# Sliding-window values in more buffers, roots inside the attention loop, page loads on GpSimd's queue, row numbers made per layer

## The chip, the cores and the metric

The kernel runs on one core of a Trainium2 chip. The metric is the device time of one execution in microseconds (us). The kernel is written instruction by instruction: every engine has its own program, and the programs meet only in semaphores (`wait_ge` and `then_inc`). The engines are TensorE (PE in the profile; its weight loads are PEld), VectorE (DVE), ScalarE (ACT), GpSimd (POOL) and SyncE (SP), which here does nothing but issue transfers.

## The reference, cut to what matters

Two layers are computed for 512 prompt tokens and for 8 x 4 sample tokens that share the weights (544 columns in all, float32):

```python
x = x + 0.5 * SwiGLU_1(RMSNorm(x))
h = RMSNorm(x); z = h @ w_in          # split into heads A, B, C
A: o_a = rms_norm(gated_delta_rule(...)) * silu(a_z)
B: o_b = dilated sliding-window attention (window cache win_k, win_v: 2048 positions per sample)
C: o_c = differential attention over a paged cache (pool_k[page_table], pool_v[page_table]),
   then rms_norm(o_c, c_norm_w) * (1 - lam_init)
x = x + concat[o_a | o_b | o_c] @ w_out
x = x + 0.5 * SwiGLU_2(RMSNorm(x))
```

A final RMSNorm follows the second layer. The outputs are the normed activations and the new states and caches.

## The kernel before, in words

Activations lie transposed: `xT` (residual) and `hT` (normed or mixed) are 8 tiles of 128 features x 544 tokens. Before the layers there is a setup. SP loads constants, `x`, small vectors, the decay weights `all_ba` and, with 12 transfers, `page_of` (the number of the page for each row of a gather; lines 427 to 434). TensorE turns `x` into `xT`, DVE copies it from PSUM (line 1556) and signals `x_new`; ACT squares the tiles (line 1508), DVE adds the squares, copies the bias tables (line 1583), and then waits for `in_pages` and works out the row numbers `cache_rows` of both layers (lines 1585 to 1592). After that DVE enters the layer loop, copies the layer's vectors (2146 to 2157) and mixes the first FFN weights (line 1617). SP issues the first weights, into the tiles `keys_values_by_token` and `weight_slots`, behind all the loads of the setup and behind a wait on `x_new`.

Each layer has a first FFN (22 groups of seven products, each product of four matrix products, line 673), the input projection (line 785), the chunked delta rule, the attention, the output projection `w_out` (line 1191) and the second FFN.

The attention is one loop over 46 chunks n. In each step TensorE turns a chunk of keys (`turn_keys`, helper at line 639), ACT copies it to `kt` (helper at line 1251), TensorE multiplies it with the queries (line 1026), and a part of the prompt's attention is done (`prompt_step(n - 3)`: scores at line 1090, DVE's `prompt_logits` at 2044 and `prompt_max` at 2051, ACT's Exp at 1454, DVE's `prompt_weights` at 2059 to 2070, turned by TensorE, multiplied with the values at 1112). The prompt's units u = 8 to 15 take three steps each: part 0 and part 1 are the logits of the two maps, part 2 is the Exp and the weights. GpSimd gathers pages of keys and values four buffers ahead (lines 592 and 600).

After the loop TensorE multiplies the weights of the sliding window with its values (line 1177). These come in 16 transfers m = 0 to 15 of 512 or 384 KB, in eight buffers: four of the keys (`k_rows_in`, in the tile hidden_or_projected) and four of the values (`v_in`, in the tile arena). m = 0 to 7 fill them; m = 8 to 15 each wait until the product four before them is done (`v_free`, `CH_C + m - 7 + RING`). The first of the `w_out` slots is loaded between m = 11 and m = 12, the second behind m = 15. At the same time ACT takes the root of the sums of squares of head group A (`rn4`, line 1491, 128 x 2176) and DVE divides the four tiles of `hT` by it (`norm_a`, lines 2035 and 2037). Then the sums go out (`row_groups` at 1071, `turn_sums`, `heads_out` at 2028).

`w_out` then waits for `pv_out` (all heads written), multiplies six of eight tiles k for the outputs o = 0 and 1, with the sums of squares of head group C in between (`square_sums`, line 770), waits for `gdone` (DVE's reciprocals at line 1781 and products at 2178 on tiles 6 and 7), and does the rest. It has 8 outputs x 8 tiles x 2 halves of 272 columns; the trace shows each as two records, so 256 of them in a layer.

## Time and profile before

| what | value |
|---|---|
| time, median of 3 runs | 3308.28 us (3301.86 to 3313.04) |
| the profiled execution | 3307.32 us, its span 3305.6 us |
| mean granted TensorE clock | 0.941 of full speed |
| PE busy | 2995.1 us (91%) |
| DVE, ACT, POOL busy | 1525.8 us (46%), 666.2 us (20%), 172.0 us (5%) |
| moved by DMA | 301.07 MB, mean 91 GB/s |

The span is the time from the first to the last instruction in the trace. A line number is that of the kernel before; where a helper issues an instruction, it is the helper's line. In a row of the timeline the first number is the start in us, the second the length, and the bracket at its end is the idle time of the engine just before, with what ended it.

### The profile page before, as it was taken

The numbers are of one execution on the slowest core, as the hardware profiler recorded it, in microseconds if no ns is written. First come the engines' busy times: TensorE is split into PE (matmuls) and PEld (weight loads), VectorE is DVE, ScalarE is ACT, GpSimd is POOL, SyncE is SP. The second block draws the span as 40 slices with busy tenths as digits, with TensorE's granted clock in tenths as the row PEclk, the third lists the DMA queues.
The fourth block names the chain that finished last, engine by engine and source line by source line (L and its number), as shares of the span: only waits on it lengthen the run. The fifth ranks groups of instructions, "written<-read, shape, count | busy, mean of one in ns | idle before, by whom it ended". The sixth has DMA issues, their size and how long they took to land.

```text
span 3305.6 us, 45920 instructions
## 1 busy us (share of the span) xinstructions
PE 2995.1 (91%) x16542; PEld 2434.1 (74%) x16542; DVE 1525.8 (46%) x2818; ACT 666.2 (20%) x1261; POOL 172.0 (5%) x201
## 2 busy tenths in 40 slices
PE   4999999997788789999979999999878978899996
PEld 3888877877765468888768888788776655688885
DVE  4444445335554444445354453453455543544544
ACT  1111001223264211110011100122343541111000
POOL 2000000000032000000000000000002310000000
PEclk7999999998899889999989999999888988899998
DMA  6432122220068623222232312222104684233121
GB/s 150 116 83 81 57 84 60 67 80 0 29 193 239 182 77 89 76 75 59 71 104 76 88 49 83 69 68 63 55 0 137 204 231 121 64 82 83 52 80 62
DMA packets 365169, 301.07 MB, mean 91 GB/s; under 512 B 20946, under 2 KB 336556, under 8 KB 364850
## 3 DMA queue, kind: packets, MB, share of 16 engines
q1 hardware_dynamic: 340060, 213.88, 23.3%
q0 software_dynamic: 24960, 85.21, 8.2%
q8 instruction: 93, 1.52, 0.2%
q14 instruction: 56, 0.46, 0.0%
HBM read 287.20 MB, written 14.45 MB: 91 GB/s over the span
## 4 chain that ended last, share of the span: by engine, by line
PE 83%; DVE 6%; ACT 3%; DMA 2%; issue 2%; DVEq 1%; SPq 1%; ACTq 0%; POOL 0%; POOLq 0%
PE banks L673 30%; PE banks L729 17%; PE banks L785 13%; PE banks L696 5%; PE banks L1191 4%; PE banks L639 3%; PE banks L859 2%; PE banks L867 1%; PE banks L871 1%; DMA arena<-in_cache_win_v 1%; PE banks L1026 1%; PE banks L1090 1%; DVE normed_or_mixed L1606 1%; DMA arena<-in_cache_v,layer_cache_rows 1%; ACT weight_slots L1454 1%
## 5 line engine op out<-in xcount | busy, mean ns | idle before, releaser
L785 PE MATMUL banks<-normed_or_mixed,weight_slots 128*128 128x272 f32 x1792 | 418.3, 396 | 10.5 <-DVE normed_or_mixed L1606 10.5
L785 PEld LDWEIGHTS banks<-normed_or_mixed,weight_slots 128*128 128x128 f32 x1792 | 344.3, 192 | 82.8 <-DVE normed_or_mixed L1606 11.9
L673 PE MATMUL banks<-arena 128*128 128x272 f32 x1408 | 347.6, 402 | 15.4 <-DVE arena L1631 15.4
L673 PE MATMUL banks<-normed_or_mixed,arena 128*128 128x272 f32 x1408 | 337.1, 393 | 0.0
L673 PEld LDWEIGHTS banks<-arena 128*128 128x128 f32 x1408 | 274.6, 195 | 75.3 <-DVE arena L1631 17.7
L673 PEld LDWEIGHTS banks<-normed_or_mixed,arena 128*128 128x128 f32 x1408 | 268.1, 190 | 54.5
L1251 ACT ACTIVATE hidden_or_projected<-banks 128x1024 f32<-128x1024 f32 (+4 forms) x160 | 137.1, 864 | 226.9 <-PE banks L639 148.0
L729 PE MATMUL banks<-hidden_or_projected,keys_values_by_token 128*128 128x272 f32 x704 | 177.0, 393 | 0.0
L729 PE MATMUL banks<-hidden_or_projected,weight_slots 128*128 128x272 f32 x704 | 169.2, 393 | 0.0
L729 PE MATMUL banks<-arena,keys_values_by_token 128*128 128x272 f32 x704 | 169.2, 393 | 0.0
L639 PE MATMUL banks<-constants,hidden_or_projected 128*128 128x128 f32 (+2 forms) x880 | 133.3, 303 | 27.7 <-DMA hidden_or_projected<-in_x_sample 11.9
L729 PEld LDWEIGHTS banks<-hidden_or_projected,weight_slots 128*128 128x128 f32 x704 | 134.1, 190 | 27.3
L729 PEld LDWEIGHTS banks<-hidden_or_projected,keys_values_by_token 128*128 128x128 f32 x704 | 134.1, 190 | 27.3
L729 PEld LDWEIGHTS banks<-arena,keys_values_by_token 128*128 128x128 f32 x704 | 134.1, 190 | 27.3
L1650 DVE TENSOR_TENSOR arena<-arena,banks 128x272 f32<-128x272 f32 x88 | 38.6, 438 | 249.3 <-PE banks L673 249.3
L696 PE MATMUL banks<-normed_or_mixed,keys_values_by_token 128*128 128x272 f32 x384 | 103.0, 414 | 51.4 <-DVE normed_or_mixed L1606 51.4
L639 PEld LDWEIGHTS banks<-constants,hidden_or_projected 128*128 128x128 f32 (+2 forms) x880 | 111.5, 157 | 46.9 <-issue 24.5
L1191 PE MATMUL banks<-normed_or_mixed,weight_slots 128*128 128x272 f32 x512 | 127.8, 415 | 8.2 <-DVE normed_or_mixed L2178 6.3
L696 PEld LDWEIGHTS banks<-normed_or_mixed,keys_values_by_token 128*128 128x128 f32 x384 | 76.9, 202 | 71.1 <-DVE normed_or_mixed L1606 55.3
L1191 PEld LDWEIGHTS banks<-normed_or_mixed,weight_slots 128*128 128x128 f32 x512 | 103.3, 203 | 32.4 <-DVE normed_or_mixed L2178 7.2
L1788 DVE COPY hidden_or_projected<-banks 128x544 f32 x28 | 20.3, 725 | 222.3 <-PE banks L785 222.3
L1274 ACT ACTIVATE arena<-banks 128x272 f32<-128x272 f32 x88 | 35.0, 397 | 343.3 <-PE banks L696 343.1
(371 smaller groups left out, 4348.7 us busy)
## 6 DMA issues: line engine op xcount, KB each, us to landing
weight_slots<-in_w_down SPq DMA_DIRECT2D x128, 256.0 KB
weight_slots<-in_w_in SPq DMA_DIRECT2D x28, 1024.0 KB
keys_values_by_token<-in_w_gate SPq DMA_DIRECT2D x48, 512.0 KB, 5.0
keys_values_by_token<-in_w_up SPq DMA_DIRECT2D x48, 512.0 KB, 5.2
weight_slots<-in_w_gate SPq DMA_DIRECT2D x40, 512.0 KB, 4.9
weight_slots<-in_w_up SPq DMA_DIRECT2D x40, 512.0 KB, 5.1
hidden_or_projected<-in_cache_win_k SPq DMA_DIRECT2D x112, 128.0 KB, 4.3
weight_slots<-in_w_down SPq DMA_DIRECT2D x64, 192.0 KB
```

Source lines behind the costliest of these rows:

```text
L639: return pe.transpose(out, in_, ident[0:rows, 0:rows])
L673: mm = pe.matmul(ps[:, bank, 0:HALF], weights[:, k, :], acts[:, k, :], start=first and k == 0, stop=k == 3, skip_group_check=True)
L696: mm = pe.matmul(ps[:, c, 0:HALF], one[:, k, :], hT[:, k, left], start=k == 0, stop=k == 3, skip_group_check=True)
L729: mm = pe.matmul(ps[:, bank, 0:HALF], weights[:, 128 * k:128 * k + 128], acts[:, k, :], start=j == 0 and k == 0, stop=j == 2 and k == n - 1)
L785: mm = pe.matmul(half(bank + 2 * u, h), wslot[:, slot, at:at + 128], hT[:, k, h * HALF:(h + 1) * HALF], start=k == 0, stop=k == KD - 1)
L859: mm = pe.matmul(ps[:, 4 if a else 7, 128 * i:128 * i + 128], m["LK"][:, 2 * a + i, :], m["T"][:, 2 * a + i, :], start=True, stop=True)
L867: mm = pe.matmul(ps[:, 2 + a, 128 * i:128 * i + 128], m["U"][:, 2 * a + i, :], m["M"][:, 2 * a + i, :], start=True, stop=True)
L871: mm = pe.matmul(ps[:, 5 + a, 128 * i:128 * i + 128], m["M"][:, 2 * a + i, :], m["U"][:, 2 * a + i, :], start=True, stop=True)
L1191: mm = pe.matmul(half(2 * (o % 4), h), wslot[:, o // 2 % 2, at:at + 128], hT[:, k, h * HALF:(h + 1) * HALF], start=k == 0, stop=k == KD - 1)
L1251: return act.activation(out, in_, ACT.Copy, scale=scale)
L1274: act.activation(p_one[:, g, :], ps[:, 3 * g, 0:HALF], ACT.Copy).then_inc(s["one_done"], 1)
L1650: dve.tensor_tensor(x, one, a, ALU.add).then_inc(s["mix_out"], 1)
```

## The change: what it does

- **Setup.** The 2 loads of `all_ba` and the 12 of `page_of` go from SP's queue to GpSimd's, ahead of GpSimd's first wait, all on `in_pages`. `in_const` and `in_x` become one semaphore, `in_start`, and ACT and DVE wait for 6 loads on `in_lam` instead of 8.
- **Row numbers.** `cache_rows` and its setup are gone. DVE makes `lay_rows` in each layer, just before the projection, and copies `lay_ba` there.
- **Values.** m = 8 and 9 get the two halves of `kt` as buffers, and are issued when the last scores are done; m = 10 to 13 take the key buffers (waiting for products 0 to 3), m = 14 and 15 two value buffers (waiting for products 4 and 5). Both `w_out` loads are issued behind m = 15.
- **Group A.** ACT takes the root of `rn4` at n = 21 of the loop, and DVE does `norm_a` at n = 23, 26, 30 and 35.
- **Group C.** Its squares and roots follow `turn_sums(0, 2)`; `square_sums` is done by TensorE after sample b = 4 of the window's values, and the DVE part before the last `heads_out`.
- **w_out.** It starts when `gdone` is complete, with tiles 0 to 3, 6 and 7 of the outputs 0 and 1, then waits for `pv_out` and does tiles 4 and 5. The PSUM banks of the outputs are renumbered.

```diff
 # SP, setup
-            for l in range(DEPTH):
-                ld(all_ba[:, l], A["w_in"][l, :, BA_COL:BC_COL]..., "in_lam")
-            for pg in range(4):
-                ... sp.dma_start(page_of[...], src).then_inc(s["in_pages"], 16)     # 12 transfers
 # SP, values of the window
                     elif m < 8:
                         sp.wait_ge(s["v_free"], l * 48 + CH_C + m - 3)
+                    elif m < 10:
+                        sp.wait_ge(s["ks_mm"], l * CH_K + CH_K + m - 7)
                     else:
-                        sp.wait_ge(s["v_free"], l * 48 + CH_C + m - 7 + RING)
+                        sp.wait_ge(s["v_free"], l * 48 + CH_C + m - 9 + RING)
...
-                    if m == 11:
-                        sp.wait_ge(s["ppt_mm"], l * 16 + 16)
-                        load_wide(l, "w_out", 0, 0)
-                load_wide(l, "w_out", 256, 1)
+                sp.wait_ge(s["ppt_mm"], l * 16 + 16)
+                for slot in range(2):
+                    load_wide(l, "w_out", slot * 256, slot)
 # GpSimd, setup
+            for l in range(DEPTH):
+                st(all_ba[:, l], A["w_in"][l, :, BA_COL:BC_COL]..., "in_pages")
+            for pg in range(4):
+                ... gp.dma_start(page_of[...], src).then_inc(s["in_pages"], 16)     # 12 transfers
             gp.wait_ge(s["setup_ev"], 11)
 # TensorE, end of the attention and w_out
                     if b == 1:
                         turn_sums(0, 2)
+                    if b == 4:
+                        square_sums(l * 14 + 12, 0, C("blk64"), sq2, 6)
+                        square_sums(l * 14 + 12, 1, C("blk64"), sq2, 0)
+                pe.wait_ge(s["gsqrt"], l * 14 + 16)
                 row_groups(6, lambda i: pv_b[:, i, :], lambda i: i // 4, 3)
...
+                pe.wait_ge(s["gdone"], l * 14 + 16)
+                pe.wait_ge(s["w_loaded0"], (l * 33 + 19 + 1) * 32)
+                for o in range(2):
+                    part(o, (0, 1, 2, 3, 6, 7), False)
                 pe.wait_ge(s["pv_out"], l * 2 + 2)
-                pe.wait_ge(s["w_loaded0"], (l * 33 + 19 + 1) * 32)
-                part(0, range(6))
-                for u in range(2):
-                    square_sums(l * 14 + 12, u, C("blk64"), sq2, 4)
-                part(1, range(6))
-                pe.wait_ge(s["gdone"], l * 14 + 16)
                 for o in range(2):
-                    part(o, range(6, KD))
+                    part(o, (4, 5))
 # ACT, attention
+                    if n == 21:
+                        act.drain()
+                        act.activation(rn4[:, :, :], rn4[:, :, :], ACT.Sqrt, ...).then_inc(s["d_root"], 1)
...
-                act.activation(rn4[:, :, :], rn4[:, :, :], ACT.Sqrt, ...).then_inc(s["d_root"], 1)   # after the loop
...
                 copy(row_sums, ps[:, 2, :]).then_inc(s["pv_sb"], 1)
+                act.wait_ge(s["pv_out"], l * 2 + 1)
+                ... square_of(l * 14 + 12, u, hT[:, 6 + u, :], sq2)                # u = 0, 1
+                ... root_of(l * 14 + 12, u, rn4, 1.0 / 64, 6 - 6 * u)              # u = 0, 1
 # DVE
-            dve.wait_ge(s["in_pages"], 16 * 12)
-            ... row_f, cache_rows of both layers                                    # setup
...
+                    if n in (23, 26, 30, 35):
+                        norm_a((23, 26, 30, 35).index(n))
...
-                for i in range(2):
-                    norm_a(i)
                 dve.wait_ge(s["pv_mm"], l * 4 + 2)
                 heads_out(6, 2)
-                for i in range(2, 4):
-                    norm_a(i)
+                for u in range(2):
+                    inverse_root(l * 14 + 12, u, rn4)
+                    o = hT[:, 6 + u, :]
+                    stt(o, o, cnorm, rn4[:, u, :], ALU.mult, ALU.mult).then_inc(s["gdone"], 1)
                 dve.wait_ge(s["pv_mm"], l * 4 + 4)
                 heads_out(4, 3)
...
                 norm(l * 3 + 1, lay_norm[:, 8:16])
+                dve.wait_ge(s["in_pages"], 16 * 14)
+                ... lay_ba, row_f, lay_rows (5 short instructions, then layer_vecs)
                 project(l)
```

## Rows read from the trace of the kernel before

**Rows 1.** The page, chain that ended last, shares by engine.
```profile
PE 83%; DVE 6%; ACT 3%; DMA 2%; issue 2%; DVEq 1%; SPq 1%; ACTq 0%; POOL 0%; POOLq 0%
```

**Rows 2.** The chain in order of time, setup (start, length, what).
```profile
34.35 10.73 DMA page_of_row<-in_page_table
...
48.72 0.69 DVE arena L1617
```

**Rows 3.** The timeline, setup.
```profile
15.45 3.97 DVE L1556 COPY residual<-banks 128x1024 f32<-128x1024 f32 x4 [0.23 <-PE banks L639]
...
21.39 0.36 DVE L1561 TENSOR_TENSOR arena<-arena 128x64 f32<-128x64 f32 x2 [1.97 <-DMA ba_weights<-in_w_in]
...
29.89 2.80 DVE L1583 COPY prompt_bias<-banks 8x512 f32<-8x512 f32 x5
...
35.75 6.33 SPq L403 DMA_DIRECT2D keys_values_by_token<-in_w_gate  x2
```

**Rows 4.** Stretches, setup: PE, PEld, DVE, ACT, POOL busy; clock, DMA share, GB/s.
```profile
6.00:8.00 2.00, 0.00 (x0) 0.00 (x0) 0.00 (x0) 0.98 (x1) 0.00 (x0) 1.00 1.01 418
...
24.00:26.00 2.00, 1.72 (x4) 0.14 (x1) 1.77 (x3) 2.00 (x5) 0.00 (x0) 0.50 0.12 2
```

**Rows 5.** The page, transfers issued: count, size, median us to landing.
```profile
keys_values_by_token<-in_w_gate SPq DMA_DIRECT2D x48, 512.0 KB, 5.0
```

**Rows 6.** The timeline, ACT and DVE behind the loop, first layer.
```profile
1103.00 1.28 ACT L1491 ACT_TABLE_LOAD   x1
...
1104.30 2.11 ACT L1491 ACTIVATE keys_values_by_token<-keys_values_by_token,constants 128x2176 f32<-128x2176 f32 x1
1106.44 3.55 DVE L2035 RECIPROCAL keys_values_by_token<-keys_values_by_token 128x544 f32<-128x544 f32 x1 [2.89 <-ACT keys_values_by_token L1491]
...
1110.70 3.55 DVE L2035 RECIPROCAL keys_values_by_token<-keys_values_by_token 128x544 f32<-128x544 f32 x1
```

**Rows 7.** The timeline, DVE in the attention loop, first layer.
```profile
996.09 0.69 DVE L2044 SCALAR_TENSOR_TENSOR weight_slots<-banks,prompt_bias 128x512 f32<-128x512 f32 x1 [2.45 <-PE banks L1090]
...
1027.81 0.18 DVE L2059 RECIPROCAL arena<-arena 128x4 f32<-128x4 f32 x1 [2.80 <-ACT weight_slots L1454]
...
1049.92 0.69 DVE L2044 SCALAR_TENSOR_TENSOR weight_slots<-banks,prompt_bias 128x512 f32<-128x512 f32 x1 [3.52 <-PE banks L1090]
```

**Rows 8.** The timeline, PE in the attention loop, first layer.
```profile
993.09 0.43 PE L639 MATMUL banks<-constants,weight_slots 128*128 128x128 f32 x2 [0.41 <-DVE weight_slots L2070]
...
1030.64 1.97 PE L639 MATMUL banks<-constants,weight_slots 128*128 128x128 f32 x8 [4.26 <-DVE weight_slots L2070]
...
1038.00 1.09 PE L639 MATMUL banks<-constants,hidden_or_projected 128*128 128x128 f32 x8
```

**Rows 9.** The timeline, window values and start of w_out, first layer.
```profile
1110.68 2.10 SPq L403 DMA_DIRECT2D hidden_or_projected<-in_cache_win_v  x4
...
1116.27 1.07 PE L1177 MATMUL banks<-hidden_or_projected,arena 128*32 128x256 f32 x16
...
1130.78 1.08 PE L1177 MATMUL banks<-arena 96*32 96x256 f32 x8 [0.31 <-DMA arena<-in_cache_win_v]
...
1137.80 7.58 PE L1191 MATMUL banks<-normed_or_mixed,weight_slots 128*128 128x272 f32 x24 [0.96 <-DVE normed_or_mixed L2028]
...
1147.05 5.66 PE L1191 MATMUL banks<-normed_or_mixed,weight_slots 128*128 128x272 f32 x24
1147.08 3.55 DVE L1781 RECIPROCAL keys_values_by_token<-keys_values_by_token 128x544 f32<-128x544 f32 x1 [9.41 <-ACT keys_values_by_token L1318]
```

**Rows 10.** The chain in order of time, same place (start, length, what).
```profile
1116.50 14.23 DMA arena<-in_cache_win_v
...
1155.87 50.95 PE banks L1191 x208
```

**Rows 11.** Stretches, same place, columns as in rows 4.
```profile
1108.00:1110.00 2.00, 1.46 (x23) 0.47 (x18) 1.99 (x1) 1.31 (x4) 0.00 (x0) 1.00 0.05 18
...
1156.00:1158.00 2.00, 2.00 (x5) 1.53 (x6) 0.51 (x1) 0.00 (x0) 0.00 (x0) 0.50 0.00 0
```

More of the change, by code:

```diff
@@ L99, in constant_arrays @@
     put("eps", np.full((128, 1), EPS))
+    put("loff", np.tile(np.arange(DEPTH) * float(POOL_PAGES * PAGE // 4), (128, 1)))
     put("one", np.ones((128, 1)))
@@ L337, in unit_at, with b_home @@
             return 8 + (step - 16) // 3, (step - 16) % 3
+        def b_home(m):
+            if m < 4 or 10 <= m < 14:
+                return "keys", (m + (2 if m < 4 else 0)) % 4
+            return ("turned", m - 8) if m in (8, 9) else ("values", m % 4 if m < 8 else m - 14)
         def b_values(m):
-            return (k_rows_in[:, (m + 2) % 4], v_in[:, m % 4])[m // 4 % 2]
+            home, slot = b_home(m)
+            if home == "turned":
+                return kt[:, slot].rearrange("p a n -> p (a n)").rearrange("p (r c) -> p r c", r=4)
+            return k_rows_in[:, slot] if home == "keys" else v_in[:, slot]
         def b_name(m):
-            return f"bv_in{m % 4}" if m // 4 % 2 else f"bk_in{(m + 2) % 4}"
+            home, slot = b_home(m)
+            return {"keys": f"bk_in{slot}", "turned": "kt_in", "values": f"bv_in{slot}"}[home]
         def b_values_in(l, m):
-            if m // 4 % 2:
-                return s[f"bv_in{m % 4}"], (l * 2 + m // 8 + 1) * 16
-            slot = (m + 2) % 4
+            home, slot = b_home(m)
+            if home == "turned":
+                return s["kt_in"], (l + 1) * 32
+            if home == "values":
+                return s[f"bv_in{slot}"], (l * (2 if slot < 2 else 1) + (2 if m > 8 else 1)) * 16
             chunks = (CH_B + RING - 1 - slot) // RING
-            return s[f"bk_in{slot}"], l * (64 * chunks + 32) + 64 * chunks + 16 * (m // 8 + 1)
+            return s[f"bk_in{slot}"], l * (64 * chunks + 32) + 64 * chunks + (32 if m > 8 else 16)
         def b_keys_in(l, m):
@@ L1185, in w_out, with part @@
             def w_out(l):
-                def part(o, ks):
+                def part(o, ks, last=True):
                     for k in ks:
@@ L1476, in attention @@
                         copy(rn4[:, i, 0:SEQ], ps[:, 3, :]).then_inc(s["gsqrt"], 1)
+                    if n == 21:
+                        act.drain()
+                        act.activation(rn4[:, :, :], rn4[:, :, :], ACT.Sqrt, bias=eps, scale=1.0 / DK).then_inc(s["d_root"], 1)
                     if n in (17, 33):
@@ L1490, in attention @@
                     .then_inc(s["b_exp"], 1)
-                act.activation(rn4[:, :, :], rn4[:, :, :], ACT.Sqrt, bias=eps, scale=1.0 / DK).then_inc(s["d_root"], 1)
                 act.wait_ge(s["pt_mm"], l * 3 + 3)
@@ L1497, in attention @@
                 copy(row_sums, ps[:, 2, :]).then_inc(s["pv_sb"], 1)
+                act.wait_ge(s["pv_out"], l * 2 + 1)
+                alone(act)
+                for u in range(2):
+                    square_of(l * 14 + 12, u, hT[:, 6 + u, :], sq2)
+                for u in range(2):
+                    root_of(l * 14 + 12, u, rn4, 1.0 / 64, 6 - 6 * u)
                 act.wait_ge(s["v_free"], l * 48 + 40 + RING)
@@ L2164, in _ @@
                 norm(l * 3 + 1, lay_norm[:, 8:16])
+                dve.wait_ge(s["in_pages"], 16 * 14)
+                alone(dve)
+                cp(lay_ba[:, :, :], all_ba[:, ds(l, 1)].rearrange("p l k n -> p (l k) n"))
+                cp(row_f, page_of[:, :, :].rearrange("p a n -> p (a n)"))
+                dve.drain()
+                dve.tensor_scalar(row_f, row_f, float(PAGE // 4), C("p32"), ALU.mult, ALU.add)
+                dve.drain()
+                dve.tensor_scalar(lay_rows[:, :], row_f, C("loff")[:, ds(l, 1)], None, ALU.add).then_inc(s["layer_vecs"], 1)
                 project(l)
@@ L2174, in _ @@
                 attention(l)
-                for u in range(2):
-                    inverse_root(l * 14 + 12, u, rn4)
-                    o = hT[:, 6 + u, :]
-                    stt(o, o, cnorm, rn4[:, u, :], ALU.mult, ALU.mult).then_inc(s["gdone"], 1)
                 dve.drain()
@@ L2183, in _ @@
                     dve.wait_ge(s["out_done"], l * 8 + o + 1)
-                    dve.tensor_tensor(tok(xT[:, o, :]), tok(xT[:, o, :]), both(2 * (o % 4)), ALU.add).then_inc(s["x_out"], 1)
+                    dve.tensor_tensor(tok(xT[:, o, :]), tok(xT[:, o, :]), both(OUT_BANK[o % 4]), ALU.add).then_inc(s["x_out"], 1)
                     add_square(l * 3 + 2, o)
```

65 lines of the change are left out of this document (26 added, 39 removed).

## The prediction, made before the changed kernel ran

> **What bounds the kernel now.** The chain that ended last comes first: TensorE holds 83% of it [rows 1], so what counts is where TensorE waits. Three places of it touch the change. I read the chain in order of time for each, then the timeline around it, then the busy times of short stretches for the clock and the transfers.
>
> At the start the chain goes over SP's queue and the page loads: the last is issued at 34.35 us and takes 10.73 to land, and DVE reaches its first FFN weights at 48.72 [rows 2]. DVE had nothing left to do but wait from 32.69, where the bias tables were copied [rows 3]. Behind the attention the chain is a transfer again: the last window values take 14.23 us [rows 10], and the end of w_out follows from there. Between these lies the attention loop, where DVE and ACT have pauses, and this change fills some of them.
>
> **Start.** x_new comes at 15.45 + 3.97 = 19.4 [rows 3]. Today SP is still issuing small loads then and issues the first weights at 35.75. With the 14 loads gone it waits for x_new alone and issues at about 20; 512 KB lands a median 5.0 us after its issue [rows 5], two of them by 27. DVE and ACT start 1.97 us sooner, as they no longer wait for the decay weights: the pause ahead of DVE's row at 21.39 ends with that load [rows 3]. All behind it moves up by that: the table copies end at 32.69 - 1.9 = 30.8. From the last page's landing to DVE's weights the road is 48.72 - (34.35 + 10.73) = 3.6 us [rows 2], for 14 short instructions; 6 of them (four that make row numbers, two copies) go: 3.6 x 8/14 = 2.1, and 30.8 + 2.1 = 32.9 to 33.1. Gain 48.72 - 33.0 = 15.7 us.
>
> Against it: GpSimd's queue now brings 14 transfers of 32-byte and 4-byte pieces while x and the constants are moving, and those have all engines busy (share 1.01, 418 GB/s). The page loads alone keep a share of 0.12 [rows 4]. Below, x is not later. Above, over the some 9 us of x's transfer the pieces take the share of an even split, and x lands 9 us later. They are nearest to the row of 0.12: 9 x 0.12 = 1.1, and with the decay weights 2 us. Start: 15.7 - 2.0 = **13.7 us faster** (6.7 to 15.7). The loads' issue on GpSimd costs nothing, since its next work waits for the table copies; without that cover the bias tables would come later, and they are read only in the attention, some 900 us on. DVE's five short instructions before the projection (about 1.7 us) lie under TensorE's first products of that stage; uncovered they cost 1.7 twice.
>
> **Inside the attention, per layer.** This work lay under the wait for the window's values, at no cost; now it lies in the loop.
>
> ACT at n = 21: one table load of 1.28, the root of 2.11 [rows 6], and a second load for the Exp behind it, 4.7 us. It stands right ahead of the Exp of u = 8, for whose weights TensorE already waits (0.41 idle at 993.09 [rows 8]), so all of it passes on: **4.7**. What is queued behind it on ACT is the Exp and the next copy of turned keys, and TensorE waits for both. The pause of TensorE becomes over 5 us, and after one of 4.26 it ran eight turns in 1.97 instead of 1.09, its lower level of 1.2 GHz; by 1038.00 it was back [rows 8]. That cost at least 0.88 and at most half of 1038.00 - 1030.64, 3.7; I take the middle, **2.4**.
>
> DVE: a tile of norm_a takes 1110.70 - 1106.44 = 4.26 [rows 6]. The pauses it lands in are 2.45 at n = 23 and about the same at n = 26, 2.80 at n = 30 and 3.52 at n = 35 [rows 7]. At n = 23 the excess of 1.8 falls while TensorE is still slow, so I count nothing more than the 2.4; n = 26 costs **1.8**, n = 30 **1.5**, n = 35 **0.7**. Behind each waits prompt_logits or prompt_weights, for it ACT's Exp, for that TensorE's turn.
>
> Sum 4.7 + 2.4 + 1.8 + 1.5 + 0.7 = **11.1 us slower per layer**. From below: only the Exp's 4.7. From above: 4.7 + 4 x 4.26 = 21.7. I take 11.1 because the pauses are in the rows.
>
> The Trainium skill says (ScalarE: Activation LUTs, What ACT_TABLE_LOAD costs) that each switch of set is a load of about 1.28 us plus a drain of about 1.38. Rows 6 agree with the load; no drain stands between it and the root. By the page the detour at n = 21 would cost 2.11 + 2 x 2.66 = 7.4 instead of 4.7, an estimate, and the sum would be 5.4 us worse over both layers.
>
> **Behind the loop, per layer.** Today m = 8 to 11 are issued at 1110.68, while the engines had run empty (share 0.05 at 1108 to 1110 [rows 11]). The values m = 8 to 15 are 4 x (0.524 + 0.393) = 3.67 MB, with w_out's first slot 4.72 MB, and they land by 1116.50 + 14.23 = 1130.73: 4.72 MB in 20.05 us, 235 GB/s [rows 9, 10]. After: m = 8 and 9 are issued some ten us sooner, when the last scores are done, and fill the empty stretch. From 1110.68 there are 2.75 MB left before w_out: 11.7 us, the last lands at 1122.4, w_out's slots at 1126.9 and 1131.3. Last product done at 1123.5 instead of 1131.86 [rows 9]. From there to w_out was 1137.80 - 1131.86 = 5.94, of which 0.96 was TensorE's wait for DVE's heads_out, now behind the first w_out products: 5.0, so 1128.5.
>
> gdone: m = 9 is done at 1116.27 + 1.07 = 1117.3. Then the sums of squares of tile 6 (1.0, four records at the pace below), a root (under 2.11 x 544/2176 + 0.2 = 0.7), and DVE's two tiles, 1155.87 - 1147.08 = 8.8 [rows 9, 10]: 1127.8. Slot 0 is there at 1126.9. Three things within 1.6 us of each other: w_out starts at 1129.3 with a margin of 0.8, against 1137.80: **8.5 us**.
>
> w_out itself: from 1137.80 to 1155.87 + 50.95 = 1206.82, 69.0 us for 256 records [rows 9, 10]. At full clock 24 take 5.66, 0.236 each: 60.4. Today come on top 2.0 for the sums of squares in its midst, 3.2 of waiting for gdone, 1.9 for a start at half clock (24 in 7.58) and about 1.8 for half clock again after the wait (0.50 at 1156 [rows 11]). The start at half clock I leave, the rest goes: 62.3, **6.7 us**.
>
> Together **15.2 us faster per layer** (9 if slot 0 or gdone is 2 us late and the clock falls again; 17 if the start is at full clock).
>
> **Sum.** -13.7 + 2 x 11.1 - 2 x 15.2 = -21.9. The profiled execution took 3307.3 (its span 3305.6), so 3285.4; the median is 1.0 above it: **3286.4 us**. A change within 0.3% (9.9 us) is about what a measurement of this kernel cannot tell from none.
>
> **Rivals.**
> *Slower: DVE's tiles find no pauses.* Every norm_a goes through in full, as the pauses of DVE belong to the same chain: 21.7 per layer, and each of the five pauses is followed by half clock (5 x 2.4 = 12). 33.7 - 15.2 = 18.5 per layer, 37 - 13.7 = 23 slower: 3331. It decides from 22 us per layer on. Against it: the pauses of 2.45 to 3.52 are waits for work issued before [rows 7]. 6%.
> *w_out's slots become the wait.* Both slots share the engines and land together at 1131.3 instead of one by one: start at 1131.3, 2 x 2.0 = 4 later: 3290. For it: the three ends stand within 1.6 us. 15%.
> *Table switches cost double.* ACT pauses as long again as each load, 2 x 1.28 more at n = 21 in each layer: 5 later, 3291.5. Against it: in rows 6 root follows load at once. 12%. The Trainium skill's drain (same section) is this case.
> *The pieces hold up x.* On another queue they share the same engines with x, which then lands 9 us later: start only 6.7, 3293.4. For it: the engines are full at that time [rows 4]. The Trainium skill (DMA: Bandwidth & Descriptors, Queues, rings and completion order) has each engine take turns between queues packet by packet. 12%.
> *The loop absorbs it.* DVE's excess vanishes in waits for cache pages and slow clock, 4.7 + 1 per layer stay: 11 sooner, 3275.5. 12%.
> The forecast itself: 43%.
>
> **Range.** Likeliest case 3279 to 3294. With the cases around it: **3268 to 3303**. Below lies an absorbed loop with a full gain at the end, above the first rival and mixtures. Faster by over 0.3%, below 3298.4: 0.82 (all cases but the first rival, less the ends of two where several go wrong). Within: 0.13. Slower: 0.05.
>
> **What the profile after would show.** Start: DVE's first weights at about 35, the w_gate loads issued at about 22, x's last piece at 12 to 15; right if TensorE's first FFN product comes 12 to 16 us sooner. Loop: two table loads around a root at n = 21, TensorE idle about 5 us there, norm_a in the loop with shorter pauses ahead of 2044; the way from the first key turn to the last scores about 11 us longer. End: no wait of over 2 us at line 1177 beyond m = 9, no sums of squares within w_out, no pause between its first 48 records and the rest, w_out 62 to 64 us. Wrong would make it: a loop over 22 us longer, an x that lands past 20, or w_out waiting for a slot of weights for over 5 us.

## The result, and the profile after

The changed kernel takes **3302.49 us** (median of 20 runs, 3292.81 to 3308.18), the kernel before 3309.07 (median of 20, 3301.86 to 3313.71 but for one run of 4077.19): ratio 0.9979, 95% interval [0.9973, 0.9985]. It is faster, by 6.6 us where 21.9 were forecast. The time lies in the range (3268 to 3303), and the likeliest case (3279 to 3294) was missed. The profiled execution took 3301.56 us, its span 3299.9 against 3305.6 before.

**The start lost 5.7 us instead of gaining 13.7.** Timeline of the changed kernel, setup (start, length, engine, line, operation, and in brackets the idle time ahead of it with what ended it):

```profile
1.34 0.43 SPq L416 DMA_DIRECT2D hidden_or_projected<-in_x_prompt  x1
...
9.27 4.63 SPq L416 DMA_DIRECT2D arena<-in_rel_bias  x1
...
28.52 1.21 SPq L416 DMA_DIRECT2D small<-in_dt_bias  x1
32.78 7.38 PE L653 MATMUL banks<-constants,hidden_or_projected 128*128 128x128 f32 x40 [32.78 <-DMA hidden_or_projected<-in_x_sample]
...
41.81 1.02 SPq L416 DMA_DIRECT2D keys_values_by_token<-in_w_gate  x2
...
54.40 0.69 DVE L1627 TENSOR_TENSOR arena<-keys_values_by_token 128x512 f32<-128x512 f32 x1
61.61 3.99 PE L709 MATMUL banks<-normed_or_mixed,keys_values_by_token 128*128 128x272 f32 x8 [9.99 <-DVE normed_or_mixed L1616]
```

The same places before: TensorE's first turns of x, SP's last load of that block, and the first FFN product.

```profile
10.40 0.43 SPq L403 DMA_DIRECT2D small<-in_dt_bias  x1
...
11.94 4.43 PE L639 MATMUL banks<-constants,hidden_or_projected 128*128 128x128 f32 x24 [11.94 <-DMA hidden_or_projected<-in_x_sample]
...
55.94 3.83 PE L696 MATMUL banks<-normed_or_mixed,keys_values_by_token 128*128 128x272 f32 x8 [24.03 <-DVE normed_or_mixed L1606]
```

Read them together. The road behind x did become short: from x's first turns to the first product it is 61.61 - 32.78 = 28.8 us, where it was 44.0. But x itself comes 20.8 us later, and SP, with 14 loads fewer on its queue, issues its last load of the block at 28.52 instead of 10.40. Not only x is late: everything that moves beside GpSimd's pieces is. The page's table of transfers (KB each, median us from issue to landing) has it for the changed kernel:

```profile
hidden_or_projected<-in_x_prompt SPq DMA_DIRECT2D x1, 2048.0 KB, 24.1
...
hidden_or_projected<-in_x_sample SPq DMA_DIRECT2D x1, 128.0 KB, 30.9
...
page_of_row<-in_page_table POOLq DMA_DIRECT2D x8, 2.0 KB, 17.6
...
ba_weights<-in_w_in POOLq DMA_DIRECT2D x2, 32.0 KB, 7.0
...
page_of_row<-in_page_table POOLq DMA_DIRECT2D x4, 4.0 KB, 16.9
```

The two parts of x took 9.9 and 10.0 us before, and the page loads, then on SP's queue with next to nothing moving beside them, 9.4 and 10.3. x is also not the load that the start waits for last. In the chain in order of time that is SP's last small one, which ACT and DVE need:

```profile
28.52 12.48 DMA small<-in_dt_bias
```

It lands at 41.0, when TensorE's turns of x are done as well (SP issues its next load, behind x_new, at 41.19). In the kernel of experiment 5, which has the same loads in the same places, x's first turns come at 26.63, 6 us sooner, and the first product still at 60.98, behind the same small load (issued 28.14, landed 40.45). So both roads are late here, and either would have given this start. The first product comes 5.7 us later than before and not 20.8, because the page loads no longer stand between x and the first weights.

**The loop is as forecast.** From the first turn of a cache page's keys to the first turn of the window's weights it took 1103.60 - 916.04 = 187.56 us before in the first layer and 190.96 in the second; now 198.31 and 202.48: **+10.8 and +11.5** for a forecast of 11.1. The ends in the first layer, before and then in the changed kernel:

```profile
916.04 1.84 PE L639 MATMUL banks<-constants,hidden_or_projected 128*128 128x128 f32 x8 [1.07 <-DVE weight_slots L1987]
...
1103.60 3.48 PE L1161 MATMUL banks<-arena,hidden_or_projected 128*128 128x128 f32 x16 [4.14 <-DVE arena L2134]
```
```profile
922.57 1.81 PE L653 MATMUL banks<-constants,hidden_or_projected 128*128 128x128 f32 x8 [1.07 <-DVE weight_slots L1997]
...
1120.88 3.60 PE L1174 MATMUL banks<-arena,hidden_or_projected 128*128 128x128 f32 x16 [4.14 <-DVE arena L2146]
```

ACT and TensorE at n = 21 in the changed kernel:

```profile
996.62 1.28 ACT L1494 ACT_TABLE_LOAD   x1
997.91 2.11 ACT L1494 ACTIVATE keys_values_by_token<-keys_values_by_token,constants 128x2176 f32<-128x2176 f32 x1
1000.04 1.28 ACT L1469 ACT_TABLE_LOAD   x1
1001.33 0.40 ACT L1469 ACTIVATE weight_slots<-weight_slots,arena 128x128 f32<-128x128 f32 x1
...
1004.63 0.69 PE L653 MATMUL banks<-constants,weight_slots 128*128 128x128 f32 x2 [5.30 <-DVE weight_slots L2080]
```

1001.33 - 996.62 = 4.71 us for the detour, with nothing between the load and the root: the 4.7 of the working. TensorE stands idle for 5.30, and in the stretch from 1004 to 1008 its granted clock is 0.50, from 1008 on 0.99 (1.2 and 2.4 GHz).

**Behind the loop it is as forecast too.** The chain in order of time, first layer, to compare with [rows 9, 10]:

```profile
1120.88 3.60 PE banks L1174 x16
...
1131.83 10.21 DMA arena<-in_cache_win_v
1142.08 0.68 PE banks L1190 x8
...
1145.97 1.11 PE banks L653 x4
1147.09 60.91 PE banks L1208 x256
```

From the window's weights to w_out: 1147.09 - 1120.88 = 26.2 us, 34.2 before (forecast 8.5 less, measured **8.0**). The wait for the last values went from 14.23 to 10.21, and w_out follows TensorE's own turns of the row sums. w_out's 256 products take 60.9 us without a pause, 69.0 before (forecast 6.7 less, measured **8.1**). In the second layer: 7.3 and 8.7.

### The profile page after: what moved, and what is told of

Its sections match the earlier page's. It is cut to its first block, busy times and chain, and to the rows that moved or that the text cites. A ratio compares the mean times of both kernels' runs of the same rounds, so it can differ in the third digit from the quotient of the medians.

```text
span 3299.9 us, 45927 instructions
## 1 busy us (share of the span) xinstructions
PE 2991.6 (91%) x16542; PEld 2433.7 (74%) x16542; DVE 1524.4 (46%) x2818; ACT 671.9 (20%) x1265; POOL 182.1 (6%) x215
## 3 DMA queue, kind: packets, MB, share of 16 engines
q1 hardware_dynamic: 333436, 213.78, 23.1%
q0 software_dynamic: 25408, 85.31, 8.7%
## 4 chain that ended last, share of the span: by engine, by line
PE 83%; DVE 7%; ACT 3%; issue 2%; DMA 2%; DVEq 2%; SPq 1%; ACTq 0%; POOL 0%; POOLq 0%
PE banks L686 30%; PE banks L742 17%; PE banks L798 13%; PE banks L709 5%; PE banks L1208 4%; PE banks L653 3%; PE banks L872 2%; PE banks L880 2%; PE banks L884 1%; PE banks L1039 1%; SPq L416 1%; DVE normed_or_mixed L1616 1%; PE banks L1103 1%; DMA arena<-in_cache_win_v 1%; PE banks L818 1%
## 5 line engine op out<-in xcount | busy, mean ns | idle before, releaser
L798 PE MATMUL banks<-normed_or_mixed,weight_slots 128*128 128x272 f32 x1792 | 419.2, 396 | 10.5 <-DVE normed_or_mixed L1616 10.5
L1798 DVE COPY hidden_or_projected<-banks 128x544 f32 x28 | 20.3, 725 | 221.3 <-PE banks L798 221.3
```

The costliest lines, as they stand in the source:

```text
L798: mm = pe.matmul(half(bank + 2 * u, h), wslot[:, slot, at:at + 128], hT[:, k, h * HALF:(h + 1) * HALF], start=k == 0, stop=k == KD - 1)
```

## The experiments

Each kernel was timed beside the kernel before on the same chip; its median in those calls was 3308.6 to 3310.9. Where nothing else is said, a kernel is the changed one with the edit shown.

### 1. All small loads of GpSimd's queue later

```diff
@@ gpsimd, first of all
-            ... the two loads into all_ba, the twelve into page_of
@@ gpsimd, ahead of "with gp.Fori(0, DEPTH) as l"
+            ... the same fourteen
```

> The changed kernel with one edit: the 14 small loads of GpSimd's queue (two of the decay weights, twelve of the page table) are issued behind the bias-table loads, just ahead of GpSimd's loop over the layers. Theory (their 4-byte and 32-byte pieces share the DMA engines with x and with SP's small loads): x's first turns on TensorE at about 12 us instead of 32.8, x_new at about 20 instead of 41, DVE's first FFN weights at about 33 to 35 instead of 54.4, the first FFN product at 40 to 42 instead of 61.6, and from there all stages unchanged, so 20 us less than the changed kernel: 3282 us (3276 to 3288). Rival 1 (the three first loads on one semaphore, or SP's shorter queue, are what makes x late): x's turns stay at 32 to 33 us and the time stays 3302 within 4. Rival 2 (the start is no bound of the whole, a later stage gives it back): first product at 41 but the time above 3292.

3277.86 us (4 runs, 3275.07 to 3281.34; 0.9905 [0.9890, 0.9920]). The timeline:

```profile
11.55 6.08 PE L653 MATMUL banks<-constants,hidden_or_projected 128*128 128x128 f32 x32 [11.55 <-DMA hidden_or_projected<-in_x_sample]
...
20.15 1.02 SPq L416 DMA_DIRECT2D keys_values_by_token<-in_w_gate  x2
...
33.60 0.69 DVE L1627 TENSOR_TENSOR arena<-keys_values_by_token 128x512 f32<-128x512 f32 x1
40.80 4.00 PE L709 MATMUL banks<-normed_or_mixed,keys_values_by_token 128*128 128x272 f32 x8 [9.98 <-DVE normed_or_mixed L1616]
```

This is the start that the prediction had drawn: weights issued at 20 (forecast "at about 20"), DVE's first weights at 33.6 (forecast 33.0). The chain goes over the same small load as in the changed kernel, now issued at 10.59 and landed at 20.3. The first product is 15.1 us sooner than before and 20.8 sooner than in the changed kernel; the total falls by 24.6, and where the other 3.8 come from is not located. Both rivals are out: one semaphore for three loads costs nothing, and a later stage gives nothing back.

### 2 and 3. The two halves of the change

The kernel before with the start part alone (loads on GpSimd's queue, `in_start`, row numbers in each layer), and the kernel before with all the rest and SP's queue left as it was.

> The kernel before with only the start part of the change: the 14 small loads on GpSimd's queue, one semaphore for the first three loads, row numbers made in each layer. Values buffers, roots and the order behind the attention are those of before. Theory: first FFN product at 61.6 us instead of 55.9, everything behind as before: 5 to 6.5 us slower than the kernel before, 3315 (3312 to 3318). Rival (the lateness comes with another part of the change): first product near 42, 3295.

> The kernel before with all of the change but the start part: the 14 small loads are on SP's queue as before and the row numbers are made once; the values' buffers, roots and first part of norm_a in the attention, and the order behind the loop are those of the changed kernel. Theory (loop and tail as forecast per layer, start untouched): the two layers give -12.3 us together by the two traces (loop +10.8 and +11.6, tail -8.0 and -7.3, w_out -8.1 and -8), less what the start gave to it, so 3309 - 11 = 3298 (3293 to 3301). By the prediction's terms: 3309 - 8 = 3301. Rival (the parts of the change add up to less since they share a cause): 3305 or more.

Start alone: 3314.87 us (12 runs; 1.0012 [1.0002, 1.0022]), 5.2 slower, with the first product at 60.85. The rest alone: 3296.98 (6 runs; 0.9957 [0.9943, 0.9971]), 12.7 faster. Together -7.5, and the whole change has -6.6: the halves add up. The start part is a loss where it stands. The rest gives 12.7 where the terms of the prediction gave 8.2; its loops are 198.45 and 202.02 us, as in the changed kernel. The kernel with the start alone has the loop of before, unchanged, and takes 191.59 and 191.23 us for it, where the kernel before took 187.56 and 190.96: in the first layer the loop's length differs by 4 us between kernels with the same loop.

### 4. The root and norm_a behind the loop again

```diff
@@ ACT
-                    if n == 21:
-                        ... Sqrt of rn4
@@ behind the last Exp of the loop
+                act.activation(rn4[:, :, :], ..., ACT.Sqrt, ...).then_inc(s["d_root"], 1)
@@ ACT, the roots of head group C: wait for gdone
-                act.wait_ge(s["gdone"], base + u + 1)
+                act.wait_ge(s["gdone"], base)      # in this call
@@ DVE
-                    if n in (23, 26, 30, 35):
-                        norm_a(...)
@@ behind b_diag: order norm_a 0, 1 | heads_out(6, 2) | norm_a 2 | tiles 6, 7 | norm_a 3
@@ TensorE, w_out
-                    part(o, (0, 1, 2, 3, 6, 7), False)
+                    part(o, (0, 1, 2, 6, 7), False)     # gdone >= l * 14 + 15
+                    part(o, (3,), False)                # gdone >= l * 14 + 16
```

> The changed kernel with the root and the four norm_a taken out of the attention loop: the root stands behind the last Exp as before, DVE does norm_a of tiles 0, 1, then the copies of tiles 6 and 7, norm_a of tile 2, the two tiles of the other norm, then norm_a of tile 3; TensorE begins w_out with k = 0, 1, 2, 6, 7 and adds 3, then 4 and 5. The buffers of the values and w_out's order stay those of the change. Theory (the work inside the loop costs 11 us per layer, and behind the loop it would fit under the waits for the values): first key turn to the softmax weights of the window 10.8 us shorter in layer 1, 11.6 in layer 2, w_out's start 0 to 2 us later counted from there, so 18 to 22 us less than the changed kernel: 3282 (3277 to 3288). Rival 1 (the early roots are what made the stretch behind the loop shorter): what the loop gives back is lost behind it, 3302 within 4. Rival 2 (DVE behind the loop is half bound): 5 us later per layer there, 3291.

3278.51 us (4 runs, 3277.24 to 3283.80; 0.9907 [0.9892, 0.9923]), 24.0 less than the changed kernel. The rows at both ends of the loop, first layer:

```profile
919.91 1.82 PE L653 MATMUL banks<-constants,hidden_or_projected 128*128 128x128 f32 x8 [1.07 <-DVE weight_slots L1998]
...
1108.43 3.37 PE L1174 MATMUL banks<-arena,hidden_or_projected 128*128 128x128 f32 x16 [4.14 <-DVE arena L2145]
...
1134.60 5.57 PE L1208 MATMUL banks<-normed_or_mixed,weight_slots 128*128 128x272 f32 x15
```

The loop is back at 188.52 us (191.56 in the second layer), and w_out still starts 26.2 us behind the window's weights (28.0 in the second layer, 27.4 in the changed kernel): DVE's four tiles, 17 us, fit under the wait for the values, once w_out doesn't need the fourth at its start. The shorter stretch behind the loop (34.2 us before) comes from the new buffers and w_out's order, not from the early root. The loops give back 20.7 us and the starts of w_out take 0.8; the rest of the 24.0 is not located.

### 5. The root alone in the loop

The kernel of experiment 4 with the Sqrt (and its two table loads) put back at n = 21 and norm_a left behind the loop.

> The kernel with all small norm work behind the loop (root and norm_a there), but with the one root put back at n = 21 of the attention loop, its four tiles of norm_a still behind the loop. Loads of the start as in the changed kernel, so first FFN product at about 61. The prediction's terms: 4.7 for ACT's detour and 2.4 for half clock = 7.1 of the 11.1 per layer, and norm_a 4.0. Theory: loop 7.1 longer than with both behind, two layers 14, 3292 (3289 to 3296). Rival (the root costs only its own 4.7): 3288. Rival (norm_a is free and the root costs it all): 3300 or more.

3297.16 us (4 runs, 3292.15 to 3298.57; 0.9958 [0.9942, 0.9975]), one us above the range expected. Loops: 198.23 and 198.38 us. Behind them w_out starts after 24.5 and 24.4 us, 1.6 and 3.6 sooner than in experiment 4: that is all that an early root buys.

By the whole loops the root alone costs 9.7 and 6.8 us per layer (forecast 4.7 + 2.4 = 7.1), and norm_a on top of it 0.1 and 4.1 (forecast 4.0). The first layer's two figures can't be taken at their word: without any root in it that loop took 187.10 (experiment 14), 187.56, 188.52 and 191.59 us, the second layer's 190.70 to 191.56. A place inside the loop is steadier. In the middle of the loop TensorE waits for DVE's prompt weights, 4.25 us in experiment 4 and here, 5.62 in the changed kernel. Counted from the loop's first turn, that wait ends in the first layer at 114.2 us in experiment 4, 121.0 here and 125.5 in the changed kernel, in the second at 118.1, 124.6 and 129.2. Up to there the root costs 6.8 and 6.5 us, and norm_a 4.5 and 4.7: the forecast's two parts, in both layers.

The total rose by 18.7 over experiment 4, the two profiled spans by 13.8; the profiled execution here is the fastest of the four, 5 below their median. The loops add 16.5 and the stretches behind them take back 5.2, so 2.5 of the 13.8 are not located.

### 6 and 7. Which of the small loads

> The changed kernel with only the twelve page loads moved behind the bias-table loads; the two loads of the decay weights stay first on GpSimd's queue. Which of the pieces hold up x? The decay weights are 2048 pieces of 32 bytes, the page loads 4096 of 4 bytes and 256 of 64 bytes. Theory by count of pieces (every piece costs about the same, 6400 make x's first turns 21 us late): 2048 / 6400 of it, x's first turns at 18 to 19 us, first FFN product at 47 to 48, 6.7 us above the kernel with all of them late: 3285. Rival (only the 4-byte pieces hurt, as they come out of a tiny source): first turns at 12 to 13, 3278.

> The changed kernel with only the two loads of the decay weights moved behind the bias-table loads; the twelve page loads stay first on GpSimd's queue. Theory by count of pieces: 4352 / 6400 of 21 us, x's first turns at about 26, first FFN product at about 55, 3292. Rival (the page pieces alone hold everything up): first turns at 32, 3299 to 3302. Rival (the decay weights alone do): first turns at 12, 3278.

Page loads late alone: 3281.14 us (4 runs; 0.9915 [0.9899, 0.9930]), x's first turns at 13.21. Decay weights late alone: 3296.34 (4 runs; 0.9961 [0.9946, 0.9976]), first turns at 30.15. The forecast by the count of pieces (18.5 and 26) is wrong, and the rivals that put all of it on the page loads (12 to 13, and 32) come close: 2048 pieces of 32 bytes delay x by 13.21 - 11.55 = 1.7 us, the page loads by 18.6. Per piece that is 0.8 ns against 4.3. These are single profiles. With all fourteen loads early, x's first turns are at 32.78, 30.69 (experiment 2), 30.29 (4) and 26.63 (5), and with none beside x between 11.55 and 12.15: differences of a few us among the late kernels can't be read from single profiles.

### 8. The same loads issued when x has landed

```diff
+            gp.wait_ge(s["in_start"], 48)
             for l in range(DEPTH):
                 st(all_ba[:, l], ...
```

> The changed kernel in which GpSimd waits for the constants and x before it issues the 14 small loads; nothing else is moved. Theory (what hurts is that the pieces share the engines with x and with SP's small loads while these move): x's first turns at 12, SP's last small load issued at 11, as with the loads moved late; the pieces now run beside the first FFN weights, which land some us later (they need 5.0 us alone), so first FFN product at 41 to 50 and 3278 to 3287. Rival (the pieces hold up whatever is moving beside them by the same 21 us): the first product at about 61, 3299 to 3302.

3295.30 us (4 runs; 0.9961 [0.9946, 0.9976]). x's first turns are at 12.15, and yet the first product comes at 53.10, past the range expected (41 to 50, 3278 to 3287) and short of the rival's 61. Now SP's last small load and the first weights are held up: ACT waits until 31.46 for `small<-in_dt_bias`, which it had at 20.3 in experiment 1, and the chain waits 22.0 us for the second of the first weights, issued at 23.86 (the median of before is 5.0 [rows 5]). Stretches of this kernel (TensorE, weight loads, DVE, ACT, GpSimd busy; clock, share of the DMA engines, GB/s):

```profile
22.00:24.00 2.00, 0.00 (x0) 0.00 (x0) 0.00 (x0) 0.00 (x0) 0.00 (x0) 0.72 0.85 12
24.00:26.00 2.00, 1.31 (x2) 0.23 (x3) 0.00 (x0) 0.00 (x0) 0.00 (x0) 0.50 0.85 5
```

Against the row of 0.12 at 2 GB/s [rows 4] this is the reading that I lacked. The same page loads keep a share of 0.12 on SP's queue and 0.85 on GpSimd's, in both cases moving next to nothing. They fill the engines with time, not with bytes. The share is no filling level that ends at 1 either: between 8 and 10 us of the changed kernel it stands at 2.40, at 71 GB/s.

### 9. The same loads on ACT's queue, from its first instruction on

```diff
-                gp.dma_start(...)
+                act.dma_start(...)     # ACT's first fourteen instructions
```

> The changed kernel with the 14 small loads issued by ACT as its first instructions instead of by GpSimd: the same pieces at the same time, on a queue of the hardware kind as SP's. Theory (on GpSimd's queue the pieces keep all 16 engines busy at 5 to 20 GB/s, share 0.6 to 0.85 in the kernel where they ran beside nothing, while on SP's queue of before they kept a share of 0.12): x's first turns on TensorE at 12 to 15 us, mean share with little data near 0.12; but ACT's issues last until 24 to 35 us, as SP's of before did, so ACT's own setup work is late and the first FFN product lies between 45 and 58. Rival (the pieces cost x the same on any queue): x's first turns at about 30 us.

3295.70 us (4 runs; 0.9947 [0.9931, 0.9964]). The timeline and one stretch:

```profile
2.00 4.54 ACTq L1253 DMA_DIRECT2D page_of_row<-in_page_table  x1
...
6.58 5.25 ACTq L1257 DMA_DIRECT2D page_of_row<-in_page_table  x2
...
11.86 0.45 ACTq L1253 DMA_DIRECT2D page_of_row<-in_page_table  x1
...
12.66 6.09 PE L643 MATMUL banks<-constants,hidden_or_projected 128*128 128x128 f32 x32 [12.66 <-DMA hidden_or_projected<-in_x_sample]
...
30.98 0.45 ACTq L1253 DMA_DIRECT2D page_of_row<-in_page_table  x1
31.45 2.10 ACTq L1257 DMA_DIRECT2D page_of_row<-in_page_table  x2
```
```profile
24.00:26.00 2.00, 2.00 (x3) 0.27 (x2) 0.00 (x0) 0.00 (x0) 0.00 (x0) 0.50 0.09 2
```

x is 1.1 us late instead of 21. On ACT's queue, which the page lists as of the hardware kind like SP's, the pieces are fed slowly: ACT is bound in issuing them until 33.6 us, and with it its own setup work, over which the chain goes. That may also be why x is spared: when it lands, at 12.66, four of the twelve page loads have been issued; on GpSimd's queue all twelve were out by 10.5. And the neighbours are not free of it: the first w_gate weights take 13.6 us to land here, 5.2 in experiment 1, and they are already issued in the stretch above, at 21.45, in which 2 GB/s move. So the queue sets the pace at which the loads go out. Whether the same pieces, in flight beside x at the same time, would hold it up less from a hardware queue was not run.

### 10. One load of 128 pieces for the whole table

```diff
-            ... twelve loads into page_of
+            gp.dma_start(page_all[:, :], A["page_table"].rearrange("b n -> (b n)").partition_broadcast(128))
+            # and DVE picks each group's rows with eight short copies in each layer
```

> The changed kernel in which the twelve page loads are one load on GpSimd's queue at the same early place: the whole page table to each partition, 128 pieces of 512 bytes, and DVE picks from it with eight short copies in each layer where it took one. The decay weights' loads stay. Theory (it is the small pieces that hold up x): as with the page loads late, x's first turns at 13 us, first FFN product at 42 to 43, 3281 (3278 to 3285). Rival (any transfer on GpSimd's queue does): first turns at 20 or later.

3284.05 us (4 runs; 0.9919 [0.9903, 0.9936]), x's first turns at 15.53, first product at 43.91. As expected in time. x is 2.3 us later than with no page load beside it (13.21, experiment 6); at the 418 GB/s of [rows 4], 64 KB would be some 0.2 us, an estimate. They are read from the same 512 bytes 128 times; that this is why is not shown.

### 11. As many 4-byte pieces from spread addresses

Page loads late, and in their early place four loads of 1024 pieces of 4 bytes, 4 KB apart in w_in, into a tile that nobody reads: extra work, everything else is computed.

> The changed kernel with the page loads late, and in their early place four loads of 1024 pieces of 4 bytes each into a tile that nobody reads, from addresses 4 KB apart in w_in (an addition to the work; the outputs are those of the kernel). The page table's pieces all come from the same 512 bytes. Theory (their count and size cost, wherever they come from; the eight loads of 64-byte pieces cost little): x's first turns at 24 to 31 us, first FFN product at 53 to 60, 3292 to 3301. Rival (what costs is that all pieces read the same 512 bytes): first turns at 13 to 16, 3281 to 3284.

3284.46 us (4 runs; 0.9918 [0.9901, 0.9934]): the rival, a little past its figures. x's first turns are at 16.74, 3.5 us late instead of 19.6. This run also lacked the eight loads of 64-byte pieces, so two more kernels split the page loads.

### 12 and 13. The four loads alone, the eight loads alone

> The changed kernel with the decay weights and the four page loads of 4-byte pieces (4096 pieces) early on GpSimd's queue and the eight of 64-byte pieces behind the bias-table loads. Against the kernel with the same four loads taken from spread addresses it differs in the address of the source alone. Theory (pieces that all read the same 512 bytes wait for each other): landing of the four at 15 us or more instead of 7.9, x's first turns at 27 to 32 instead of 16.7, 3294 to 3301. Rival (the address is nothing, and the eight loads held x up): first turns at 16 to 18, 3284.

> The changed kernel with the decay weights and the eight page loads of 64-byte pieces (256 pieces of the same 512 bytes) early on GpSimd's queue, the four of 4-byte pieces behind the bias-table loads. Theory (256 pieces are few): as with 128 pieces of 512 bytes, x's first turns at 14 to 17, 3281 to 3286. Rival (it is these loads that held x up): first turns at 27 or later, 3294 or more.

Four early: 3298.86 us (10 runs; 0.9972 [0.9961, 0.9983]), first turns at 33.07. Eight early: 3279.68 (4 runs; 0.9915 [0.9898, 0.9932]), first turns at 14.02. The pair that settles it, first the kernel with the four real loads, then the one with the spread source:

```profile
33.07 4.52 PE L654 MATMUL banks<-constants,hidden_or_projected 128*128 128x128 f32 x24 [33.07 <-DMA hidden_or_projected<-in_x_sample]
```
```profile
page_of_row<-in_page_table POOLq DMA_DIRECT2D x4, 4.0 KB, 17.1
```
```profile
16.74 4.48 PE L658 MATMUL banks<-constants,hidden_or_projected 128*128 128x128 f32 x24 [16.74 <-DMA hidden_or_projected<-in_x_sample]
```
```profile
spread_to<-in_w_in POOLq DMA_DIRECT2D x4, 4.0 KB, 7.9
```

Four loads, 4096 pieces of 4 bytes, on the same queue at the same time, into 32 partitions each; one source is 512 bytes in all, the other spread over 16 MB. The first hold x up by 33.07 - 13.21 = 19.9 us, the second by 3.5, and the totals differ by 14.4. So it is where the pieces come from that makes these loads slow and x late: one table of 512 bytes, of which each 4-byte word is read 32 times, against words that are all different and far apart. Whether the repeated words or the small region do it was not separated. That GpSimd's queue lets the slowness spread, by taking all the loads at once, is what experiments 8 and 9 suggest; with the pace held equal it was not tested.

### 14. Both mends together

Experiments 1 and 4 in one kernel.

> Both mends at once: the 14 small loads behind the bias-table loads, and the root and norm_a behind the loop. Theory (the two are apart in time and add up): 3302.5 - 24.6 - 24 = 3254 us (3249 to 3260). Rival (they share a gain, as the start's gain is in part lost to a later layer start): 3262 or more.

**3257.07 us** (5 runs, 3256.61 to 3259.43; 0.9845 [0.9832, 0.9859]): 52 us below the kernel before and 45 below the changed one. The two gains of 24.6 and 24.0 add up to within 3.2 us. The last wait ahead of w_out in the first layer is there for DVE, 0.27 us of it; the second reciprocal of tiles 6 and 7, the product that gives TensorE the last of them, and the start:

```profile
1109.78 3.54 DVE L1792 RECIPROCAL keys_values_by_token<-keys_values_by_token 128x544 f32<-128x544 f32 x1
1113.40 0.78 DVE L2154 SCALAR_TENSOR_TENSOR normed_or_mixed<-normed_or_mixed,small,keys_values_by_token 128x544 f32<-128x544 f32 x1
1114.10 3.54 DVE L2046 RECIPROCAL keys_values_by_token<-keys_values_by_token 128x544 f32<-128x544 f32 x1
...
1114.32 6.00 PE L1208 MATMUL banks<-normed_or_mixed,weight_slots 128*128 128x272 f32 x19 [0.27 <-DVE normed_or_mixed L2154]
```

## Why the prediction was wrong

Point by point, by its steps:

- **Start, the road without SP's page loads: right.** Forecast 15.7 us sooner with x in time; experiment 1 has 15.1.
- **Start, what the pieces do to x: this step failed.** It took 2 us, "nearest to the row of 0.12", with 9 us as the upper bound. Measured: x 20.8 us later than before, more than twice the bound, and the start is 5.7 us later instead of 13.7 sooner. The path was incomplete too: the sum followed x alone, and SP's own small loads, which the prediction had waiting for nothing, were held up as much (the last issued at 28.52 instead of 10.40, landed at 41.0 instead of 14.7), so that the chain goes over them. This step alone is 19.4 us, and "an x that lands past 20" was among what the prediction named as making it wrong; the rest of the change came out 3.2 us better than forecast by the profiled spans, 4.5 by experiment 3. The rival "the pieces hold up x" had the right direction, transfers that hold each other up on shared engines, and 12%; its price of 9 us was wrong for the same reason.
- **Why the estimate failed.** It carried a share measured on one queue over to another. The 0.12 belongs to page loads on SP's queue, fed so slowly that SP was bound in issuing them (from 18.94 to 34.8 us). On GpSimd's queue the twelve are issued in 7.2 us, and the stretches show a share of 0.85 at 5 and 12 GB/s (experiment 8). The trace of before held a warning that was not priced: the page loads, of 2 and 4 KB, took a median 9.4 and 10.3 us to land, at a share of 0.10 to 0.12. A transfer that is slow with nothing beside it is slow by itself, and may take its time from what stands beside it. The bound of an even split over x's own 9 us was no upper bound either: the page loads were under way for some 17 us each in the changed kernel.
- **How x waits for them.** With the change the hardware queue has 6624 packets fewer (340060 before, 333436 after) and GpSimd's 448 more (24960 and 25408), which is 32 for each of the fourteen loads: 14 pieces in a packet on average there. The Trainium skill (DMA: Bandwidth & Descriptors, Queues, rings and completion order) says that an engine drains a whole packet of one queue before it turns to the next. With that, each of x's packets would wait for a whole packet of slow reads. The counts fit; that the turns go so was not measured by a run of its own.
- **Inside the attention: right** in sum (10.8 and 11.5 for 11.1). The two parts held as well where they can be told from the loop's own spread (experiment 5: 6.8 and 6.5 for 7.1, 4.5 and 4.7 for 4.0). The 2.4 was called the middle of 0.88 and 3.7, which is 2.3; nothing hangs on it. ACT's detour was 4.71 for 4.7. The Trainium skill's drain of about 1.38 us at a switch of tables (ScalarE: Activation LUTs, What ACT_TABLE_LOAD costs) does not show in this trace: two loads of 1.28 and the root of 2.11 leave 0.04 of the 4.71 us.
- **Behind the loop: right in sum.** 8.0 and 7.3 for 8.5; w_out 8.1 and 8.7 for 6.7. Within the first, the last product of the values was done 21.9 us behind the window's weights instead of the 19.9 worked out, and from there to w_out it took 4.3 us instead of 5.8. It still starts at half clock (0.50 from 1146 to 1150), as the sum had it. What was off in w_out is the pace: 0.236 us per product came from 24 records in 5.66, and over a long run they go at 0.230 (221 in 50.81 in experiment 14), 256 x 0.006 = 1.5 us less.
- **Cover for DVE's row numbers, slots of weights as the wait, table switches at double cost, an absorbed loop:** nothing of these appeared. From the first product to the first key turn of the loop it is 860.1 us before, 861.0 in the changed kernel and 859.2 in experiment 1.

The change need not have paid for the early root and norm_a. They were priced rightly, at 11 us per layer, and experiment 4 keeps the shorter stretch behind the loop without them.

## What to carry to other kernels

Price a small transfer by its time to land when nothing is beside it, not by its bytes or by its share on another queue; before it is moved to a time at which a large transfer runs, ask how fast its queue will let it out, which loads move in that time (the small ones that the chain waits for as well as the large one), and whether all its pieces read the same few bytes. Put such loads where nothing is moving that the chain waits for, or read the small table once. And of work that a change pulls forward, test whether it fits behind the wait that it is meant to shorten, if only the first consumer's order is turned.

## What the runs showed of the hardware that was not expected

- 4096 pieces of 4 bytes from one 512-byte table took 17.1 us to land and made the first turns of x, which come on another queue, 19.9 us later; as many from addresses 4 KB apart took 7.9 and cost 3.5.
- 2048 pieces of 32 bytes on GpSimd's queue cost x only 1.7 us, 256 pieces of 64 bytes from the 512-byte table 0.8, 128 pieces of 512 bytes from it 2.3.
- The same fourteen loads cost x 1.1 us on ACT's queue, where four of the twelve page loads were out when x landed, and 21.2 on GpSimd's (32.78 against 11.55 with none), where all were. On ACT's and SP's queues the issuing engine stood until 33.6 and 34.8 us, and on ACT's the weights beside them still took 13.6 us to land instead of 5.2.
- A DMA share of 0.85 can go with 5 GB/s, and the share can pass 1 (2.40 at 71 GB/s): it tells how long packets are under way, not how much they move.
